# State products from side-by-side high and low parts, and one output product per head and chunk

**Profiler page.** One profiled execution on the slowest core, in us unless ns is written; L12 is line 12 of the kernel. 1 busy time (PEld: TensorE's weight loads), 2 busy tenths in 40 slices (PEclk: granted clock), 3 DMA queues, 4 the chain that ended last, 5 costly groups with the idle time before them and its releaser, 6 DMA issues.

```text
span 353.3 us, 4834 instructions; the slowest of 8 cores (350.6 to 353.3 us)
## 1 busy us (share of the span) xinstructions
PE 335.1 (95%) x1868; PEld 285.8 (81%) x1868; DVE 255.0 (72%) x309; ACT 231.2 (65%) x328; POOL 9.7 (3%) x11
## 2 busy tenths in 40 slices
PE   1599999999999999999999999999999999999992
PEld 1599989997888888897998888887778888888881
DVE  1544899777779864666589658596897997887743
ACT  3568778876278624445678286756689977797713
POOL 0000000000000018000000000000000000000000
PEclk9999999999999999999999999999999999999997
DMA  7998995449630030747999979977999999999601
GB/s 158 300 333 287 295 299 170 119 135 278 188 114 1 1 104 17 182 138 180 259 310 296 307 249 267 314 240 204 308 329 334 330 330 336 344 333 333 211 0 59
DMA packets 13526, 79.42 MB, mean 225 GB/s; under 512 B 1632, under 2 KB 1856, under 8 KB 5440
## 3 DMA queue, kind: packets, MB, share of 16 engines
q1 hardware_dynamic: 13360, 79.10, 73.0%
q10 hardware_dynamic: 144, 0.02, 0.0%
HBM read 78.59 MB, written 0.52 MB: 224 GB/s over the span
## 4 chain that ended last, share of the span: by engine, by line
PE 94%; DMA 3%; ACT 1%; DVE 0%; SPq 0%; issue 0%; DVEq 0%; ACTq 0%
PE ps L1445 29%; PE ps L1447 28%; PE ps L1446 28%; PE ps L1609 3%; DMA w_raw<-wk_in 3%; PE ps L1666 1%; PE ps L1501 1%; PE ps L1670 1%; PE ps L1505 1%; PE ps L1489 1%; PE ps L1644 1%; PE ps L1657 0%; PE ps L1481 0%; SPq L550 0%; SPq L549 0%
## 5 line engine op out<-in xcount | busy, mean ns | idle before, releaser
L1018 DVE TENSOR_TENSOR w_raw_lo<-w_raw,w_hi 128x2048 fp32r<-128x2048 f32 x61 | 137.4, 2285 | 13.5 <-ACT w_hi L615 13.4
L615 ACT ACTIVATE w_hi<-w_raw 128x2048 fp32r<-128x2048 f32 x62 | 116.6, 1907 | 9.1 <-DMA w_raw<-w_in 9.0
L1445 PE MATMUL ps<-w_hi,a_hi 128*128 128x512 f32 (+1 forms) x232 | 92.5, 399 | 11.3 <-DVE w_raw_lo L1136 11.0
L1446 PE MATMUL ps<-w_raw_lo,a_hi 128*128 128x512 f32 (+1 forms) x232 | 90.5, 390 | 0.0
L1445 PEld LDWEIGHTS ps<-w_hi,a_hi 128*128 128x128 f32 x232 | 44.6, 192 | 21.7 <-issue 9.1
L1447 PE MATMUL ps<-w_hi,own_x_lo 128*128 128x512 f32 (+2 forms) x136 | 52.9, 389 | 0.0
L1446 PEld LDWEIGHTS ps<-w_raw_lo,a_hi 128*128 128x128 f32 x232 | 44.8, 193 | 8.3
L1447 PE MATMUL ps<-w_hi,a_lo 128*128 128x512 f32 x96 | 37.7, 393 | 0.0
L1445 PE MATMUL ps<-w_hi,xt_hi 128*128 128x272 f32 x112 | 33.8, 302 | 0.0
L1447 PE MATMUL ps<-w_hi,xt_raw_lo 128*128 128x272 f32 x112 | 31.9, 285 | 0.0
L1446 PE MATMUL ps<-w_raw_lo,xt_hi 128*128 128x272 f32 x112 | 31.9, 285 | 0.0
(11 more groups left out here) (217 smaller groups left out, 535.6 us busy)
## 6 DMA issues: line engine op xcount, KB each, us to landing
w_raw<-w_in SPq DMA_DIRECT2D x62, 1024.0 KB, 11.7
xt_raw<-xt_in SPq DMA_DIRECT2D x7, 512.0 KB, 6.5
xr_raw<-xr_in SPq DMA_DIRECT2D x7, 512.0 KB, 10.6
w_raw<-wk_in SPq DMA_DIRECT2D x3, 528.0 KB, 11.8
mem_raw<-mem_in SPq DMA_DIRECT2D x1, 1024.0 KB, 5.5
w_raw<-wk_in SPq DMA_DIRECT2D x2, 264.0 KB, 6.2
own_x<-xt_in SPq DMA_DIRECT2D x2, 256.0 KB, 5.0
h<-x_in SPq DMA_DIRECT2D x1, 512.0 KB, 11.7
```

The costliest lines, as they stand in the source:

```text
L615: return A.activation(dst, src, ACT.Copy, scale=scale)
L1018: V.tensor_tensor(lo_of(u), raw_of(u), hi_of(u).bitcast(F32), ALU.subtract).then_inc(w_lo_ready, 1)
L1445: T.matmul(dst, a_hi, b_hi, start=start, stop=False)
L1446: T.matmul(dst, a_hi, b_lo, start=False, stop=False)
```

**Timings so far.**

| what | before |
|---|---|
| time, median of 3 runs | 354.63 us (354.43 to 354.67) |
| the profiled execution's own time | 355.09 us |
| its span, slowest core | 353.3 us |
| spans of all 8 cores | 350.6 to 353.3 us |
| TensorE busy | 335.1 us, 95% of the span |
| VectorE busy | 255.0 us, 72% |
| ScalarE busy | 231.2 us, 65% |
| DMA | 79.42 MB, mean 225 GB/s |
| chain that ended last | TensorE 94%, DMA 3%, ScalarE 1% |

**Reference program.**

```python
attn = jnp.where(lower, a_lo, a_up)
intra = jnp.einsum('bhnij,bhnjv->bhniv', attn, vc)
contrib = jnp.einsum('bhnjk,bhnjv->bhnkv', kc * jnp.exp(b_last - bcum), vc)
decay = jnp.moveaxis(jnp.exp(b_last[:, :, :, 0, :]), 2, 0)[..., None]
s_prev = carry_states(decay, jnp.moveaxis(contrib, 2, 0))   # s = decay * s + contrib
inter = jnp.einsum('bhnik,bhnkv->bhniv', qc * eb, s_prev)
return from_chunks(intra + inter)
```

**Patch.** The low and the high weight parts now lie in one tensor, `w_parts`, and the high and low parts of the turned keys lie side by side in `tt`. `states` makes one product per head and k-tile: 128 rows of keys (64 high, 64 low) by 256 columns (128 low, 128 high). Its result has four quarters; ScalarE and VectorE add three of them into the state, and leave out low by low. Each head's queries (64 rows) are copied below or above its 64 rows of masked scores in `at`, and its state stands in the same way beside the values in `vs`, so that `outputs` has one product of 128 rows per head and chunk in place of a score product over both chunks and a state product per chunk. The scores of GLA share two banks, and the second chunk's decays are formed per head on partitions 64 to 127.

```diff
@@ -185,8 +185,11 @@
 
         ps = ctx.enter_context(nc.psum_tensor("ps", [P, 8, 512], F32))
 
-        w_raw, w_lo = split_in_place("w_raw", [P, RAW_SLOTS * UNIT + KEY_PAD])
-        w_hi = sb("w_hi", [P, HI_SLOTS * UNIT + KEY_PAD], F32R)
+        RAW_COLS, HI_COLS = RAW_SLOTS * UNIT + KEY_PAD, HI_SLOTS * UNIT + KEY_PAD
+        with ExitStack() as raw_only:
+            w_raw = sb("w_raw", [P, RAW_COLS], F32, raw_only)
+        w_parts = sb("w_parts", [P, RAW_COLS + HI_COLS], F32R)
+        w_lo, w_hi = w_parts[:, 0:RAW_COLS], w_parts[:, RAW_COLS:RAW_COLS + HI_COLS]
         consts = sb("consts", [P, C_TABLES])
         gains = sb("gains", [P, NGAIN])
...
@@ -211,8 +214,7 @@
             xt_raw, xt_lo = split_in_place("xt_raw", [P, XT_SLOTS, D], r1)
             xt_hi = sb("xt_hi", [P, XT_SLOTS, D], F32R, r1)
         with ExitStack() as r1:
-            tt_hi = sb("tt_hi", [P, KT, 512], F32R, r1)
-            tt_lo = sb("tt_lo", [P, KT, 512], F32R, r1)
+            tt = sb("tt", [P, KT, 2 * HEADS, 2, DK], F32R, r1)
         with ExitStack() as r1:
             mk_hi = sb("mk_hi", [P, KT, N_MEM], F32R, r1)
             mk_lo = sb("mk_lo", [P, KT, N_MEM], F32R, r1)
@@ -235,10 +237,9 @@
             yc = sb("yc", [P, 2 * D], F32, r2)
             with ExitStack() as mixer:
                 gla_t = sb("gla_t", [P, 8, P], F32, mixer)
-                ret_t = sb("ret_t", [P, 6, P], F32, mixer)
+                ret_t = sb("ret_t", [P, 4, P], F32, mixer)
                 at = sb("at", [P, 2 * HEADS, P], F32, mixer)
-                v_own = sb("v_own", [P, D], F32, mixer)
-                state = sb("state", [P, 2, 4, DV], F32, mixer)
+                vs = sb("vs", [P, 2, D], F32, mixer)
                 mem_raw, mem_lo = split_in_place("mem_raw", [P, KT, N_MEM], mixer)
                 mem_hi = sb("mem_hi", [P, KT, N_MEM], F32R, mixer)
             with ExitStack() as ff:
...
@@ -470,10 +473,23 @@
 
             return ap.rearrange("p (b a c) -> p b a c", b=2, a=2)
 
-        def two_banks(bank):
-
-
-            return ps[:, bank:bank + 2, 0:2 * P].rearrange("p a (b c) -> p b a c", b=2)
+        def two_banks(bank, col=0, rows=slice(0, P)):
+
+
+            return ps[rows, bank:bank + 2, col:col + 2 * P].rearrange("p a (b c) -> p b a c", b=2)
+
+        def state_part(rows, bank, e):
+
+            return ps[rows, bank:bank + 2, :].rearrange("p b (a e c) -> p (b a) e c", a=2, e=2)[:, :, e, :]
+
+        def place_queries(g, turned, move):
+
+            for r in range(2):
+                for e in range(2):
+                    there, cols = slice((1 - e) * DK, (2 - e) * DK), slice(e * CHUNK, (e + 1) * CHUNK)
+                    dst = at[there, g * HEADS:(g + 1) * HEADS, cols].rearrange("p (b a) c -> p b a c", b=2)[:, :, r, :]
+                    last = move(dst, turned(r)[:, :, cols])
+            return last
 
         def xt_slot(n):
...
@@ -764,7 +780,7 @@
 
             def t_hi_of(f):
                 act.wait_ge(t_done, f + 1)
-                copy(tt_hi[:, f, :], ps[:, T_BANK[f % 3], :], gains[:, G_MIX + f:G_MIX + f + 1]).then_inc(t_hi_ready, 1)
+                copy(tt[:, f, :, 0, :], heads(ps[:, T_BANK[f % 3], :], 2 * HEADS), gains[:, G_MIX + f:G_MIX + f + 1]).then_inc(t_hi_ready, 1)
 
             def own_decays():
...
@@ -805,8 +821,19 @@
             copy(gla_t[:, 0:4, :], ps[:, 6, :].rearrange("p (b t) -> p b t", b=4))
             copy(gla_t[:, 4:8, :], ps[:, 7, :].rearrange("p (b t) -> p b t", b=4)).then_inc(gla_t_ready, 1)
 
-            act.wait_ge(proj_done, U_VG - U_Q + 1)
-            copy(v_own[:, 0:512], ps[:, 2, :], rstd[:, 0:1]).then_inc(v_ready, 1)
+            act.wait_ge(at_zeroed, 1)
+            act.wait_ge(gla_t_ready, 1)
+            place_queries(0, lambda r: gla_t[r * DK:(r + 1) * DK, 0:2, :], copy).then_inc(gla_q_ready, 1)
+
+            def values_of(g, bank):
+
+                act.wait_ge(proj_done, U_VG - U_Q + 1 + g)
+                for e in range(2):
+                    rows = slice(e * CHUNK, (e + 1) * CHUNK)
+                    last = copy(vs[rows, e, g * 512:(g + 1) * 512], ps[rows, bank, :], rstd[rows, 0:1])
+                last.then_inc(v_ready, 1)
+
+            values_of(0, 2)
 
             act.wait_ge(mem_loaded, 16)
             for kt in range(KT):
@@ -815,16 +842,11 @@
             def state_of(g, bank):
 
                 act.wait_ge(s_done, g + 1)
-                for r in range(2):
-                    rows = slice(r * DK, (r + 1) * DK)
-                    last = copy(state[rows, 0, 2 * g:2 * g + 2, :],
-                                ps[rows, bank, :].rearrange("p (b c) -> p b c", b=2)[:, :, r * DV:(r + 1) * DV])
-                last.then_inc(s_ready, 1)
-
-            state_of(0, 7)
+                copy(heads(vs[DK:P, 0, g * 512:(g + 1) * 512]), state_part(slice(0, DK), bank, 1)).then_inc(s_moved, 1)
+
+            state_of(0, 0)
             split_to(U_MK + 2)
-            act.wait_ge(proj_done, U_VG - U_Q + 2)
-            copy(v_own[:, 512:D], ps[:, 5, :], rstd[:, 0:1]).then_inc(v_ready, 1)
+            values_of(1, 5)
             state_of(1, 2)
             split_to(U_MK + 4)
 
...
@@ -1184,8 +1206,8 @@
 
             def t_lo_of(f):
                 dve.wait_ge(t_hi_ready, f + 1)
-                V.scalar_tensor_tensor(tt_lo[:, f, :], ps[:, T_BANK[f % 3], :], gains[:, G_MIX + f:G_MIX + f + 1],
-                                       tt_hi[:, f, :].bitcast(F32), ALU.mult, ALU.subtract).then_inc(t_lo_ready, 1)
+                V.scalar_tensor_tensor(tt[:, f, :, 1, :], heads(ps[:, T_BANK[f % 3], :], 2 * HEADS), gains[:, G_MIX + f:G_MIX + f + 1],
+                                       tt[:, f, :, 0, :].bitcast(F32), ALU.mult, ALU.subtract).then_inc(t_lo_ready, 1)
 
             def gla_operands():
 
@@ -1228,43 +1250,56 @@
                     V.tensor_tensor(gate[:, :], gate[:, :], sig[:, :], ALU.mult).then_inc(swish_ready, 1)
                     lo_to(U_VR + 2)
 
+            dve.wait_ge(at_zeroed, 1)
             dve.wait_ge(ret_turned, 1)
             V.tensor_copy(ret_t[:, 0:4, :], ps[:, 0, :].rearrange("p (b t) -> p b t", b=4))
-            V.tensor_copy(ret_t[:, 4:6, :], ps[:, 1, 0:2 * P].rearrange("p (b t) -> p b t", b=2)).then_inc(ret_t_ready, 1)
-
-            dve.wait_ge(at_zeroed, 1)
+            place_queries(1, lambda r: ps[r * DK:(r + 1) * DK, 1, 0:2 * P].rearrange("p (b t) -> p b t", b=2), V.tensor_copy).then_inc(ret_t_ready, 1)
+
             dve.wait_ge(score_done, 1)
 
             def masked(c):
                 return mixer_table(c, P).bitcast(U32).unsqueeze(1).unsqueeze(1).broadcast_to([P, 2, 2, P])
 
-            def at_of(g):
-                return at[:, g * HEADS:(g + 1) * HEADS, :].rearrange("p (b a) c -> p b a c", b=2)
-
-            chain.done(V.copy_predicated(at_of(0), masked(C_CUM), two_banks(LOW_BANK)))
-            V.copy_predicated(at_of(0), masked(C_SUFC), two_banks(UP_BANK))
-            V.tensor_tensor(at_of(1), two_banks(RET_BANK), by_rows(mixer_table(C_DM, HEADS * P)), ALU.mult).then_inc(at_ready, 1)
+            def at_of(g, rows=slice(0, P)):
+                return at[rows, g * HEADS:(g + 1) * HEADS, :].rearrange("p (b a) c -> p b a c", b=2)
+
+            dve.wait_ge(gla_q_ready, 1)
+            chain.done(V.copy_predicated(at_of(0), masked(C_CUM), two_banks(SCORE_BANK)))
+            V.copy_predicated(at_of(0), masked(C_SUFC), two_banks(SCORE_BANK, 2 * P))
+            for e in range(2):
+                own = slice(e * CHUNK, (e + 1) * CHUNK)
+                last = V.tensor_tensor(at_of(1, own)[:, :, :, own], two_banks(RET_BANK, 0, own)[:, :, :, own],
+                                       by_rows(mixer_table(C_DM, HEADS * P)[own, :])[:, :, :, own], ALU.mult)
+            last.then_inc(at_ready, 1)
 
             for kt in range(KT):
                 dve.wait_ge(mem_hi_ready, kt + 1)
                 dve.wait_ge(mem_sq_ready, 1)
                 V.scalar_tensor_tensor(mem_lo[:, kt, :], mem_raw[:, kt, :], gains[:, G_MEM + kt:G_MEM + kt + 1],
                                        mem_hi[:, kt, :].bitcast(F32), ALU.mult, ALU.subtract).then_inc(mem_lo_ready, 1)
-            lo_to(U_MK + 2)
+
+            def first_state(g, bank):
+
+                whole = heads(vs[DK:P, 0, g * 512:(g + 1) * 512])
+                dve.wait_ge(s_moved, g + 1)
+                chain.done(V.tensor_tensor(whole, whole, state_part(slice(0, DK), bank, 0), ALU.add))
+                V.tensor_tensor(whole, whole, state_part(slice(DK, P), bank, 1), ALU.add).then_inc(s_ready, 1)
 
             def second_state(g, bank):
 
                 dve.wait_ge(contrib_done, g + 1)
                 dve.wait_ge(s_ready, g + 1)
-                for b in range(2):
-                    d = dec[:, b:b + 1] if g == 0 else consts[:, C_RDEC + b:C_RDEC + b + 1]
-                    for r in range(2):
-                        rows, c = slice(r * DK, (r + 1) * DK), b * 2 * DV + r * DV
```

(70 more changed lines are left out.)

**Outcome.** The edit saved 0.72% of the run time.

| what | before | after |
|---|---|---|
| time, median | 354.67 us (9 runs beside it, 354.43 to 355.48) | 352.38 us (9 runs, eight of them 351.40 to 353.63) |
| ratio after to before | | 0.9928, 95% interval 0.9908 to 0.9947 |
| span of the slowest core, profiled execution | 353.3 us | 349.6 us |
| spans of the 8 cores | 350.6 to 353.3 us | 344.0 to 349.6 us |
| TensorE busy | 335.1 us | 330.0 us |

The ninth run of the changed kernel took 389.0 us, with the clock of one die at 0.82 to 0.85, and a fifth run of the first experiment took 365.65 us, with the clock of two cores at 0.91 to 0.92; both count in the medians and are left out of the ratios. By the ratio the kernel became faster by 2.6 us (0.7%), where 6.0 were forecast, and the time lies above the range.

A forecast was written before the change was run, and what follows sets the result against it. TensorE, busy 95% of the span, was taken to bound the kernel. State products -3.9, output products -2.6, decay products +0.2 and a wait +0.3 sum to -6.0 us, giving 348.6 us, range 347.3 to 351.4.

The forecast's parts named there:

- State products: TensorE's state products: 48 become 32 matmuls a group at 0.121 us each, two groups save 3.9 us.
- the forecast way to a slower kernel: State products: two-piece operand streams at half speed, 15.4 us against 11.6, kernel takes 356.3 us; chance of slower 0.04.
- Output products: TensorE's outputs for eight heads: four records a head at about 0.11 us, 6.18 us become 3.6, 2.6 saved.
- Decay products and contributions: On TensorE, two more tiny decay products cost about 0.2 us; the contributions keep their columns.
- Extra work of VectorE and ScalarE: Between 130 and 158 us, some 3 us more on VectorE and 2.5 on ScalarE, expected hidden in idle time.
- The tight operand: Low part of the first memory key: shorter outputs eat nearly all its 2.8 us slack, about 0.3 us of wait.
- The full DMA from 260 us on: DMA engines as full as TensorE there, but not at 220 to 240 us, so loads simply shift forward.

The follow-up runs named there:

- the first experiment: The changed kernel with the split of the fourth memory-key weight unit moved behind the second key block on ScalarE and VectorE: 347.86 us, ratio to the kernel before 0.9805.

**Why the prediction was too good.**

The forecast was 348.6 us, 6.0 us less; it came to 352.4 us, and by the ratio over the runs 2.6 us less. The direction, the place and even the kind of wait were forecast, but not its length. The main cause of the small gain is a wait that the shorter work lays open: the third block of memory keys waits 2.1 to 2.9 us on one core of each pair for an operand that stands, in the order of ScalarE and VectorE, behind the split of a weight unit whose load lands late; and the idle stretch drops TensorE's clock to 0.50, for another 1.2 to 1.6 us. With only that split moved behind the second key block, the changed kernel takes 347.9 us instead of 352.4.

Point by point:

- **State products** (forecast: 48 become 32 per group, each at its old price of 0.12 us, 3.9 us saved). Right: a group went from 5.80 to 3.94 us, 3.7 us for both. The operand in two distant pieces streams like one in one piece, so the forecast way to a slower kernel did not come about.
- **Output products** (forecast: 6.18 us become 3.6, as four records of 0.11 us per head remain). The direction was right and the term was mis-sized: they take 1.90 us, 0.06 us a record, so 4.3 us are saved and not 2.6. The two chunks' products now use all 128 rows and 64 columns each, and run in alternation. The Trainium skill, in "TensorEngine Tiling (Array Packing)", section "When to Use Tiling", gives a factor of two for a stationary operand of 64 columns; the trace roughly agrees, with 32 records in 1.90 us, where eight records of 128 stationary columns and as many moving ones took 0.87 us in the kernel before, 0.11 us each.
- **Decay products and contributions** (forecast: 0.2 us more for the decays, the contributions as before). Right: from the product before the decays to the one behind them it took 1.08 us instead of 0.79, and a group of contributions 1.0 us instead of 1.1.
- **Extra work of VectorE and ScalarE** (forecast: some 3 and 2.5 us, hidden). Right but for a little: busy times rose by 3.5 and 2.1 us, and with the wait gone the cores end at 343.2 to 344.6 us. Two of those cores wait 0.3 and 0.4 us for ScalarE's copies of the values, which no core of the kernel before does.
- **The tight operand** (forecast: 2.8 us of slack, nearly eaten by 2.6 us of shorter outputs, 0.3 us of wait). This is the step that failed. The slack was read on one core only, core 3. The load behind the operand took 6.0 us on that core, but 7.8 us on core 6 of the same kernel before, where the slack was 1.1 us. From the release of the load to the stored operand it took 12.4 us on core 6, and TensorE wanted the operand 13.5 us after the release. On core 7 of the changed kernel the same path takes 12.3 us, but TensorE wants the operand after 9.5 us, as the outputs shrank by 4.3 us and not by 2.6; hence the wait of 2.9 us, where it was 0.24 us on a core whose load took 5.0 us. Two errors add up here: the outputs sized right against the slack of core 3 would have given 4.3 - 2.8 = 1.5 us of wait, the outputs as forecast against the slack of core 6 would have given 2.6 - 1.1 = 1.5 us.
- **The clock** (not in the forecast). A wait was priced at its own length. After it the clock was at its lower level: the next key block took 4.47 us, instead of 3.25 us on a core that hardly waited and 2.9 us with no wait at all. With the idle time filled by 24 useless products of 2.85 us the clock stayed at 1.00 and the kernel took 351.4 us, no longer than without them.
- **The full DMA from 260 us on** (forecast: the loads shift forward). Right: TensorE has no wait there, and the gain reaches the end.

The sum by measured terms, for the slow core: -3.7 - 4.3 + 0.3 + 2.9 + 1.2 = -3.6 us, against 3.7 us less span of the slowest core in the profiled execution. That it fits so well is in part luck. It sets core 3 of one execution against core 7 of another; core 7 itself went from 351.6 to 349.6 us, 2.0 us less, as it reached the outputs only 2.6 us earlier and not 3.4, and the rest was not traced further. The profiled execution of the changed kernel was also the fastest of its nine (351.40 us), that of the kernel before, at 355.09 us, was above its median, and the ratio over the runs gives 2.6 us. In other executions the slowest core had a mean clock down to 0.985, against 0.993 in the profiled one, so the loss by the clock may be larger in them; that was seen in no trace and stays open.

Without the wait the terms give -3.7 - 4.3 + 0.3 = -7.7 us. With the split moved behind the second key block the spans of the eight cores fell by 7.9 us in the mean, from 351.8 to 343.9 us, and the time by 7.2 us in the medians and 6.9 us by the ratio, one of its four runs being 350.17 us.

**What to carry to other kernels.**

Before shortening work on the busiest engine, list what that work has been covering, and read the slack of each such operand on every core, as the worst core sets the time. An operand that comes out of an in-order engine inherits the lateness of everything queued before it, also of a load that it has nothing to do with; putting the short, urgent store ahead of the long split took one moved step on each of the two engines here and gave 4.4 us. A new wait on TensorE may have to be priced with the slow clock behind it: here waits of 2.1 to 2.9 us did, and waits up to 1.0 us did not.

**What was not expected of the hardware.**

Products of 128 rows by 64 stationary columns that alternate between the two halves of the columns start in pairs, and a pair took the time of one product of 128 columns: on core 7 pairs start at 155.82, 155.98 and 156.09 us, and 32 records take 1.90 us, 0.06 us each. The 64 rows by 64 columns before the change took 0.09 us a record, four in 0.37 us, though they alternated too. Their pairs start at 160.07 and 160.23 us and the next shape at 160.44, so that the first step is as long as the first step of the new group; with a change of shape after every two pairs, these rows do not show what that shape costs in a long group.

On core 5 of the changed kernel, which waited 2.09 us ahead of the third key block, the products behind the wait ran at full pace for another 1.2 us before the clock fell to 0.50.

Two neighbouring cores that could start the load of the same 1 MB unit 1.2 us apart (cores 0 and 1, at 150.13 and 151.37 us) had it 3.9 us apart (155.12 and 158.97 us): a small lead at the release becomes a large one at the landing.
